# Sums of squares of the attention heads' outputs: full float32 operand, or a high and a low part in fp32r

## The edit

ScalarE squares each head's output twice, once into an fp32r tile `sq_hi` and once into the float32 tile `sq_o`. VectorE subtracts the first from the second into `sq_lo`, which takes the place of `sq_o`. TensorE then sums the two parts with an fp32r matrix of ones, four matmuls of 272 columns in place of two float32 products. The new semaphore `o_sq_split` counts the subtractions. `ones_r` is written once on VectorE.

```diff
@@ -188,8 +188,9 @@
         v_hi = at("v_hi", [P, 5, 2, VD], F32R, V_AT)
         v_lo = at("v_lo", [P, 4, 2, VD], F32R, V_AT + 5120)
         q_lo = at("q_lo", [P, 2, NT], F32R, V_AT + 9216)
-        pv_hi = at("pv_hi", [P, 2, 2 * VD], F32R, V_AT + 14336)
-        pv_lo = at("pv_lo", [P, 2, 2 * VD], F32R, V_AT + 16384)
+        pv_hi = at("pv_hi", [P, 2, 2 * VD], F32R, V_AT + 13568)
+        pv_lo = at("pv_lo", [P, 2, 2 * VD], F32R, V_AT + 15616)
+        ones_r = at("ones_r", [P, P], F32R, V_AT + 17664)
         o_hi = at("o_hi", [P, KT, NT], F32R, V_AT)
         Y = at("Y", [P, KT, NT], F32, V_AT)
         s1 = at("s1", [P, 1792], F32, S_AT)
@@ -197,6 +198,8 @@
         pt_lo = at("pt_lo", [P, 1024], F32R, S_AT + 10496)
         stage = at("stage", [P, 2, 5, P], F32, S_AT + 4096)
         sq_o = at("sq_o", [P, NT], F32, S_AT + 9216)
+        sq_lo = at("sq_lo", [P, NT], F32R, S_AT + 9216)
+        sq_hi = [at("sq_hi0", [P, NT], F32R, S_AT + 9216 + TILE), at("sq_hi1", [P, NT], F32R, BIG + (4 * KT - 1) * TILE)]
         rr_end = at("rr_end", [P, NT], F32, S_AT + 9216 + TILE)
         R_AT = room(7 * 552 * 4)
         U = at("U", [P, 2, 552], F32, R_AT)
@@ -262,6 +265,7 @@
             sem, ("bias_ready", "scores_done", "biased", "max_ready", "exp_done", "norm_step", "p_ready"))
         p_turned, pt_hi_ready, pt_lo_ready, pv_done, o_placed = map(
             sem, ("p_turned", "pt_hi_ready", "pt_lo_ready", "pv_done", "o_placed"))
+        o_sq_split = sem("o_sq_split")
         o_squared, o_ssq, o_rs, o_normed, o_hi_ready, o_lo_ready = map(
             sem, ("o_squared", "o_ssq", "o_rs", "o_normed", "o_hi_ready", "o_lo_ready"))
         wg_zero, wg_landed, hist_ready, conv_first, conv_step, gates_done, lru_act, lru_step = map(
@@ -904,9 +908,13 @@
 
             def sub_ssq(l, p, u):
                 g2 = 2 * (4 * l + p) + u
-                pe.wait_ge(o_squared, g2 + 1)
+                pe.wait_ge(o_sq_split, g2 + 1)
                 pe.wait_ge(lru_act, 5 * g2 + 2)
-                ones_sum(sq_o, 2).then_inc(o_ssq, 1)
+                for half in range(2):
+                    c = slice(HT * half, HT * half + HT)
+                    pe.matmul(PX[:, 2 + half, 0:HT], ones_r[:], sq_hi[p // 3][:, c], start=True, stop=False)
+                    mm = pe.matmul(PX[:, 2 + half, 0:HT], ones_r[:], sq_lo[:, c], start=False, stop=True)
+                mm.then_inc(o_ssq, 1)
 
             def turn_k(l, p, m):
                 g = 4 * l + p
@@ -1515,6 +1523,7 @@
                 g2 = 2 * (4 * l + p) + u
                 act.wait_ge(o_placed, NW * (4 * l + p + 1))
                 need(act, o_ssq, g2, first=p + u == 0)
+                act.activation(sq_hi[p // 3][:], O[:, 2 * p + u, :], ACT.Square)
                 act.activation(sq_o[:], O[:, 2 * p + u, :], ACT.Square).then_inc(o_squared, 1)
 
             def sub_log(l, p, u):
@@ -2017,6 +2026,8 @@
 
             def first_bias():
 
+                dve.wait_ge(ident_ready, 1)
+                dve.tensor_scalar(ones_r[:], ident[:], 0.0, 1.0, ALU.mult, ALU.add)
                 dve.tensor_scalar(bias_s[:, 0, :], bias_s[:, 1, :], -0.5 / SCALE, None, ALU.mult)
                 dve.tensor_scalar(bias_p[:, 0, :], bias_p[:, 1, :], -0.5 / SCALE, None, ALU.mult)
                 dve.tensor_scalar(bias_s[:, 1, :], bias_s[:, 1, :], -0.25 / SCALE, None, ALU.mult).then_inc(bias_ready, 1)
@@ -2118,6 +2129,10 @@
                 dve.tensor_copy(last[:, l, 3:6, f], U[:, u, NS:NS + 3]).then_inc(lru_step, 1)
                 dve.tensor_copy(last[:, l, 6:7, f], tm[:, PR + NP_ - 1:PR + NP_]).then_inc(lru_step, 1)
                 dve.tensor_copy(last[:, l, 7:8, f], tm[:, NS - 1:NS]).then_inc(lru_step, 1)
+
+            def square_rest(l, p, u):
+                dve.wait_ge(o_squared, 2 * (4 * l + p) + u + 1)
+                dve.tensor_tensor(sq_lo[:], sq_o[:], sq_hi[p // 3][:].bitcast(F32), ALU.subtract).then_inc(o_sq_split, 1)
 
             def sub_norm(l, p, u):
                 g2 = 2 * (4 * l + p) + u
@@ -2376,6 +2391,7 @@
                         if i == 3 and p > 0:
                             split_lo(pair_tile(l, p, 5))
                         if i == 2 and p > 0:
+                            square_rest(l, p - 1, 0)
                             lru_a(l, p - 1, 0)
                         if i == 3 and p > 0:
                             conv(l, p - 1, 1)
@@ -2400,6 +2416,7 @@
                                 dve.wait_ge(rs_tok_ready, l + 1)
                                 past_lo(l, p)
                             else:
+                                square_rest(l, p - 1, 1)
                                 lru_a(l, p - 1, 1)
                             v_rows(l, p, 0)
                             if p > 0:
@@ -2434,6 +2451,7 @@
                     if i > 0:
                         split_lo(gate_b_tile(l, i + 2) if i < 6 else mixer_tile(l, T_WA, 0, i - 6))
                     if i == 2:
+                        square_rest(l, 3, 0)
                         lru_a(l, 3, 0)
                     if i < 2:
                         dve.wait_ge(ga_done, 2 * (4 * l + 3) + i + 1)
@@ -2447,6 +2465,7 @@
                         lru_b(l, 3, 0)
                         sub_norm(l, 3, 0)
                     if i == 5:
+                        square_rest(l, 3, 1)
                         lru_a(l, 3, 1)
                     if i == 6:
                         lru_b(l, 3, 1)
```

## What the kernel has to compute

```python
def _rms(x, g):
    x32 = x.astype(jnp.float32)
    y = x32 * lax.rsqrt(jnp.mean(x32 * x32, axis=-1, keepdims=True) + EPS) * g.astype(jnp.float32)
    return y.astype(x.dtype)

# in _layer, for 8 heads of V_DIM = 128
o = _diff_attn(q1, q2, k1, k2, v, ...)
o = _rms(o, p['g_sub']) * (1.0 - lam_init)
branch_a = o.reshape(B, T, ATTN_V) @ p['w_branch_attn']
```

## Where the time went without the edit

| what | value |
|---|---|
| median of 3 runs | 1968.31 us (1966.69 to 1970.43) |
| the profiled execution's own time | 1966.05 us |
| its span | 1963.2 us |
| TensorE (PE) busy | 1920.9 us, 98% of the span |
| VectorE (DVE) busy | 1277.0 us, 65% |
| ScalarE (ACT) busy | 1061.2 us, 54% |
| GpSimd (POOL) busy | 191.1 us, 10% |
| chain that ended last | PE 87%, ACT 6%, DVE 4% |
| granted TensorE clock | 0.996 of full speed |

### Its profile

The page is one execution under the profiler, slowest core; times in us unless marked ns, Lnnn a source line. Parts: engine busy times, 40 slices in busy tenths (PEclk is TensorE's granted clock), DMA queues, the critical chain, the costliest instruction groups (busy, mean ns, idle before and its releaser), DMA issues.

```text
span 1963.2 us, 37319 instructions
## 1 busy us (share of the span) xinstructions
PE 1920.9 (98%) x15214; PEld 1880.6 (96%) x15214; DVE 1277.0 (65%) x2334; ACT 1061.2 (54%) x1715; POOL 191.1 (10%) x242
## 2 busy tenths in 40 slices
PE   7999999999999999999999999999999999999997
PEld 7999999999998999999989999999999999999997
DVE  6667676765437766666667676767644388666666
ACT  6466666665236644444565757575732475444445
POOL 4312121100110000000041212120001000000000
PEclk9999999999999999999999999999999999999998
DMA  5323232222332332333313232322232323332221
GB/s 140 105 66 108 71 96 71 85 76 75 93 101 65 99 95 87 86 97 96 98 55 101 66 105 70 103 81 75 76 86 86 97 71 92 92 112 88 87 90 65
DMA packets 275709, 172.32 MB, mean 88 GB/s; under 512 B 7592, under 2 KB 271104, under 8 KB 275552
## 3 DMA queue, kind: packets, MB, share of 16 engines
q1 hardware_dynamic: 268000, 155.47, 27.0%
q0 software_dynamic: 7520, 14.59, 2.4%
q10 hardware_dynamic: 32, 0.04, 0.0%
HBM read 158.86 MB, written 11.21 MB: 87 GB/s over the span
## 4 chain that ended last, share of the span: by engine, by line
PE 87%; ACT 6%; DVE 4%; issue 2%; DMA 0%; SPq 0%; ACTq 0%; DVEq 0%
PE PJ L778 37%; PE PJ L1054 19%; PE PX L1115 13%; PE PJ L960 5%; PE PJ L790 3%; PE PX L989 2%; PE PX L1007 1%; PE PX L902 1%; PE PX L1027 1%; ACT w_hi L1286 1%; PE PX L790 1%; DVE T L1951 1%; PE PX L892 1%; DVE Y L1873 1%; DVE X L1876 1%
## 5 line engine op out<-in xcount | busy, mean ns | idle before, releaser
L1841 DVE TENSOR_TENSOR w_lo<-w_raw,w_hi 128x1024 fp32r<-128x1024 f32 x236 | 299.1, 1269 | 187.7 <-ACT w_hi L1286 186.6
L1286 ACT ACTIVATE w_hi<-w_raw 128x1024 fp32r<-128x1024 f32 x236 | 247.4, 1052 | 204.4 <-DMA w_raw<-in_w_down 120.3
L778 PE MATMUL PJ<-h_hi,w_hi 128*128 128x272 f32 x1536 | 328.4, 295 | 2.6 <-DVE T L1951 1.9
L778 PE MATMUL PJ<-h_hi,w_lo 128*128 128x272 f32 x1536 | 316.6, 288 | 0.0
L778 PE MATMUL PJ<-h_lo,w_hi 128*128 128x272 f32 x1536 | 315.9, 287 | 0.0
L778 PEld LDWEIGHTS PJ<-h_hi,w_hi 128*128 128x128 f32 x1536 | 239.5, 189 | 10.8 <-issue 8.8
L778 PEld LDWEIGHTS PJ<-h_lo,w_hi 128*128 128x128 f32 x1536 | 240.4, 188 | 0.0
L778 PEld LDWEIGHTS PJ<-h_hi,w_lo 128*128 128x128 f32 x1536 | 240.0, 189 | 0.0
L1054 PE MATMUL PJ<-u_hi,w_hi 128*128 128x272 f32 (+2 forms) x1016 | 215.8, 288 | 0.0
L1054 PE MATMUL PJ<-u_hi,w_lo 128*128 128x272 f32 (+2 forms) x1016 | 214.3, 288 | 0.0
L1054 PE MATMUL PJ<-u_lo,w_hi 128*128 128x272 f32 (+2 forms) x1016 | 213.9, 287 | 0.0
(11 more groups left out here) (409 smaller groups left out, 4760.9 us busy)
## 6 DMA issues: line engine op xcount, KB each, us to landing
w_raw<-in_w_in SPq DMA_DIRECT2D x110, 512.0 KB, 3.7
w_raw<-in_w_down SPq DMA_DIRECT2D x64, 512.0 KB, 3.6
w_raw<-in_w_up SPq DMA_DIRECT2D x62, 512.0 KB, 5.2
w_raw<-in_w_branch_attn SPq DMA_DIRECT2D x16, 512.0 KB, 3.6
w_raw<-in_w_branch_lru SPq DMA_DIRECT2D x16, 512.0 KB, 3.6
w_raw<-in_w_out SPq DMA_DIRECT2D x16, 512.0 KB, 3.6
out_prompt_k<-stage POOLq DMA_DIRECT2D x16, 256.0 KB, 2.8
out_prompt_v<-GA POOLq DMA_DIRECT2D x8, 512.0 KB, 5.6
```

Of the source, the lines that this page charges most:

```text
L778: mm = pe.matmul(PJ[:, buf, half, 0:HT], w[a], src[b][:, k0 + k, HT * half:HT * half + HT], start=first and k == 0 and a + b == 0, stop=en ...
L1286: act.activation(w_hi[:, n.hi, :, :], raw(n), ACT.Copy).then_inc(w_hi_ready, 1)
L1841: dve.tensor_tensor(low(n)[:], raw(n), w_hi[:, n.hi, :, :].bitcast(F32), ALU.subtract).then_inc(w_lo_ready, 1)
```

## On the chip

About level: a run takes 0.37% more time than it did.

| | before | after |
|---|---|---|
| median | 1967.19 us (7 runs) | 1974.03 us (7 runs) |
| lowest and highest | 1965.40 to 1970.43 us | 1971.79 to 1977.78 us |
| the profiled execution's own time | 1966.05 us | 1977.78 us |
| its span | 1963.2 us | 1974.5 us |

The ratio is 1.0037 with a 95% interval of 1.0025 to 1.0048: the kernel became slower by 6.8 us. Some 2.4 us of the 11.3 arise away from the heads' sums: 0.9 us in the first 30 us of the kernel, and 1.5 us near 620 us, where the granted clock was 0.94 over 606 to 634 us and had been 1.00 over the same work before the change (600 to 628 us).

The account below looks back on a forecast made before the run. The prediction took TensorE, busy 98% of the span, to bound the kernel: 1968.3 - 6.6 (saved on the heads' sums) + 0.6 (given back for delays) = 1962.3 us, between 1958.5 and 1966.5 us.

Parts of the forecast that it names:

- The saving on TensorE: At each head's sum: four fp32r matmuls take 0.50 us where the float32 passes took 0.91 us, 0.41 us saved a head.
- TensorE bounds the kernel: Whole kernel: TensorE is busy 98% of the span, has 87% of the chain of waits, and works gapless at the change.
- the 6.6 us that had been forecast: Over 2 layers of 8 heads: 16 x 0.41 us saved on TensorE's sums, counted as the kernel's gain.
- Neither engine is the limit; what matters is whether the parts come before TensorE asks: Added Square (0.64 us, ScalarE) and subtraction (0.72 us, VectorE): tight at a pair's second head, low part 1.1 us early.
- VectorE's gap: At a pair's second head: VectorE idles 0.79 us after its weight split ends at 344.99, room for the subtraction.
- The first head of a pair has more: At a pair's first head: more margin for the low part than the second head's 1.1 us.
- I give back 0.6 us: Plain projections: delays may push evacuations or weight splits into TensorE's path; existing waits total 1.9 us, so 0.6 us is added.
- the counter-case: All 16 heads: both added operations (0.64 + 0.72 us) wholly on TensorE's path against 0.41 saved, about 1983.5 us; slower had chance 0.05.

## Review

### Why the prediction was wrong

The forecast was 1962.3 us, 6 us faster; measured were 1974.03 us against 1967.19 us, 6.8 us slower.

**The saving on TensorE: right.** It was put at 0.41 us a head from the spacing of fp32r matmuls (0.125 us) against two float32 products (0.91 us). The four matmuls took 0.52 us, a saving of 0.39 us where transposes follow. With the high part summed twice in place of high and low (one Square, no subtraction) and an earlier evacuation of V, the three pairs of the second layer's projections gained 0.81 us a pair, and the kernel took 1964.88 us (ratio 0.9986).

**"TensorE bounds the kernel", so that its saving is the kernel's: wrong, and the first failed step.** With TensorE's new sums alone, without the second Square and without the subtraction (the low part left out), the kernel took 1968.21 us against 1967.88 us before, a ratio of 1.0001 (0.9991 to 1.0010), so the 6.6 us that had been forecast did not come. Beside TensorE's work in each pair runs a chain through ScalarE and VectorE (weight splits, gate activations, the recurrent branch of both heads, the evacuation of V) of 31.35 us, and TensorE needs its end. Before the change it ended 0.08 to 0.12 us before TensorE's need. A shorter sum only brings TensorE to that point earlier: in that run it waited there six times for 0.56 to 0.94 us. In the two gate stages it likewise ran into the gate activations (0.5 us, no wait before) and the low part of the outputs (1.03 us, about 0.6 before). A 98% busy TensorE and a chain of waits that goes 87% through TensorE were read as room on the other engines. They hid a second chain of nearly the same length.

**"Neither engine is the limit; what matters is whether the parts come before TensorE asks": wrong, and the second failed step.** At the second head of a pair the parts were in time (0.69 us before the sum, where 1.1 us was forecast), and the subtraction fitted VectorE's gap as forecast (0.79 us of idle time became 0.15 us). But the second Square stands in ScalarE's queue ahead of a weight part and the gate activations, and moved all of them by 0.55 us, with V's evacuation behind them. In the kernel after the change the chain up to V is 31.97 us and TensorE waits 1.15 to 1.16 us for it in each of six pairs, 6.9 us in all. Putting the second Square back into the kernel with TensorE's new sums alone took it from a ratio of 1.0001 to 1.0022, about 4 us, and made the waits on V in layer two longer by 0.55 us each. Taking V out some 1 us earlier in VectorE's order, with all of the change kept, took the kernel from 1974.03 to 1966.95 us, by 7.1 us. That is the main cause of the slowdown: work added to a ScalarE and VectorE chain that had no slack, with TensorE's saving lost at the same place.

**"The first head of a pair has more" room, with the gate stages counted alike: wrong on VectorE and in the gate stages.** The low part of a pair's first head was ready some 6 us before its sum, but VectorE's gap there was 0.47 us, too short for the subtraction, and the chain up to V grew there by 0.07 us. The last head's subtraction stands in VectorE's order behind the evacuation of a tile that TensorE finishes right before the sum, so TensorE always waits for both, 1.93 us a layer. The clock fell behind it in both layers of the profiled kernel after, 1.7 us of work in the first. The wait itself takes the place of others: with V taken out earlier and the clock full behind the wait, that stage took 143.84 us, against 143.77 us with the subtraction also moved ahead. Moving the subtraction alone changed the median by 0.1 us only.

**"I give back 0.6 us" from the existing waits of 1.9 us: mis-sized.** That row of waits is unchanged at 1.9 us. Existing waits show chains that are longer than TensorE's work; the chains that hurt here were shorter by a tenth of a microsecond, and these show no wait at all. The Trainium skill, page "Perfetto Trace Analysis", section "Optimization Strategy", looks for the gaps of the limiting engine and what ends them; in the trace of before there was no gap at V, and there the kernel lost most. Here the slack had to be looked for between the end of each evacuation and the matmul that it releases.

**Named in the counter-case, and too large.** The way to the slower side, 1983.5 us, had both added operations on TensorE's path at all 16 heads. On the path was mainly the Square, 0.55 us at the second head of six pairs, with TensorE's own saving lost beside it.

What stays open: stages of the two traces add up to 8.6 us against 6.8 us by the medians; the traces show one execution each, and the clock fell at other places in different ones. The share of the subtraction, some 3 us, rests on ratios whose intervals overlap. The earlier evacuation of V was not tried in the kernel before the change; TensorE has no listed wait on V there. Why the clock falls behind a wait in one layer and not behind an equal one in the other was not tried.

### What to carry to other kernels

When one engine is busy for 98%, measure for each hand-over to it how long before its need the other engines are done; where that was a tenth of a microsecond, as here, a saving on the busy engine of 0.8 us a pair showed no gain, and an operation put ahead on another engine cost its full 0.55 us a pair. An operation that is added ahead of others in an engine's queue has to be followed to the last thing behind it that the limiting engine needs, not only to its own result. Here the order of VectorE's queue alone, with V taken out ahead of two products and four small copies, was worth 7.1 us.

### What the runs showed of the hardware

Behind a TensorE wait of 1.93 us the granted clock was 0.57 of full speed over the next 4 us in one layer of the profiled kernel and 0.65 in the other, partly at 1.2 GHz. In a kernel that differed only by where V is taken out, the same wait was followed by 0.59 in the first layer and by 1.00 in the second. Behind a wait of 1.16 us the clock stayed at 1.00. So a cost of some 1.5 us (the stage took 145.28 us with the fall and 143.81 us with the wait and the fall gone) can hang on such a wait in one place and not in the next. The windows below, of the kernel after the change, begin at the ends of the wait of 1.93 us in the first layer, of the one in the second, and of a wait of 1.16 us; the clock is the third number from the end.

```profile
450.70:454.70 4.00, 4.00 (x19) 4.00 (x20) 1.95 (x3) 3.94 (x5) 0.00 (x0) 0.57 0.32 94
1422.60:1426.60 4.00, 4.00 (x22) 4.00 (x23) 1.94 (x3) 3.94 (x5) 0.00 (x0) 0.65 0.31 94
356.05:360.05 4.00, 4.00 (x34) 3.85 (x36) 3.44 (x5) 2.96 (x5) 3.34 (x6) 1.00 1.04 291
```
